# Inverting small blocks by substitution on VectorE inside the delta-rule loop of a two-layer trunk

## The diff under test

Levels 0, 1 and 2 are gone. The diagonal 8x8 blocks are inverted on VectorE: the products are masked and reduced to a table of 8 columns, one TensorE product spreads the rows of each block over its partitions, seven pairs of small operations substitute row by row, and the result is expanded to block-diagonal form. Levels 3, 4 and 5 stay as they were; level 6 works on 64x64 halves, with copies on ScalarE. The products are split: the first one, the 8x8 inverses and their turn for unit u+1 are done inside unit u, and level 6 of unit u in the beginning of unit u+1. A third set of operands (`ARt`, `BKt`) lies in X, so X is loaded again later. The loops over units are unrolled. Ahead of the loop: the norm of the keys takes exp(-0.5 ln) on ScalarE in place of a root there and a reciprocal on VectorE; the shift's first product goes from VectorE to ScalarE, as does the square of the decay; two products of the RG-LRU group and one sum go from GpSimd to VectorE. In the experts the combining product waits for the outputs of all experts but the last, not for the end of the row sums.

```diff
-            for u in range(1, 8):
-                rate_sigmoid(u)
...
             def key_norm(ft):
-                dve.wait_ge(kk_sq, (4, 4, 8, 8)[ft] - 1 + ft % 2)
-                v = ksq[:, ft, :]
-                step(nc.vector.tensor_scalar(v, v, 1e-12, None, ALU.max))
-                step(nc.vector.reciprocal(v, v))
-                nc.vector.tensor_tensor(kk[:, ft, :], kk[:, ft, :], v, ALU.mult).then_inc(kk_ready, 1)
+                dve.wait_ge(kk_sq, FT + ft + 1)
+                nc.vector.tensor_tensor(kk[:, ft, :], kk[:, ft, :], ksq[:, ft, :], ALU.mult).then_inc(kk_ready, 1)
...
-            pe.wait_ge(over_end, l + 1)
+            pe.wait_ge(m["out_ready"], EXPERTS * (l + 1) - 1)
...
+            def first_masks(u):
+                for h in range(2):
+                    dve.wait_ge(f_done, 3 * u + h + 1)
+                    step(nc.vector.tensor_tensor(heads(bdm, h), m4(bank[4 + h][:, :]), four(strict8[u % 2]), ALU.mult))
+                step(nc.vector.tensor_reduce(C8, bdm.rearrange("p a (b j) -> p a j b", j=8), AX.X, ALU.add))
+                nc.vector.tensor_tensor(R8, C8.unsqueeze(1).to_broadcast([P, 8, 8, 8]),
+                                        E8.unsqueeze(2).unsqueeze(3).to_broadcast([P, 8, 8, 8]), ALU.mult).then_inc(f_out, 1)
...
+            def block_inverse(u):
+                d, Tt = u % 2, Tb[u % 2]
+                step(nc.vector.tensor_copy(W8, E8.unsqueeze(1).to_broadcast([P, 8, 8])))
+                dve.wait_ge(f_done, 3 * u + 3)
+                for i in range(7):
+                    k, js = (i, slice(i + 1, 8)) if d == 0 else (7 - i, slice(0, 7 - i))
+                    row_ = m8(bank[6][:, k * 64:(k + 1) * 64])[:, :, js]
+                    step(nc.vector.tensor_tensor(S8[:, :, js], row_, W8[:, :, k:k + 1].to_broadcast([P, 8, 7 - i]), ALU.mult))
+                    step(nc.vector.tensor_tensor(W8[:, :, js], W8[:, :, js], S8[:, :, js], ALU.add))
...
+                    nc.vector.tensor_tensor(Tt[:, ps, 1, :].rearrange("p a (b j) -> p a b j", j=8),
+                                            W8[:, ps, :].unsqueeze(2).to_broadcast([P, 4, 16, 8]),
...
+            def unit(u):
...
+                ready(0, 1, 2)
+                level_masks(u, 3)
+                rest_masks(u, 0)
+                ready(3)
+                level_sums(u, 3)
+                rest_masks(u, 1)
+                ready(4)
+                rest_masks(u, 2)
+                level_masks(u, 4)
+                ready(5)
+                rest_masks(u, 3)
+                level_sums(u, 4)
+                if nxt is not None:
+                    first_masks(nxt)
+                level_masks(u, 5)
+                if nxt is not None:
+                    first_products_out(nxt)
+                    block_inverse(nxt)
+                level_sums(u, 5)
...
+            def last_z(u):
+                src, dst = HALF[u % 2], HALF[1 - u % 2]
+                pe.wait_ge(t_copied, copied(u) + (7 if u < UNITS - 1 else 5))
+                for p in range(8):
+                    mm = nc.tensor.matmul(bank[3][dst, p * HD:(p + 1) * HD], Mb[u % 2][src, p, 0, dst], Tb[u % 2][src, p, 0, src],
+                                          start=True, stop=True)
+                mm.then_inc(z_done, 1)
...
+            def unit(u):
+                prev = ((u - 1) // 2, (u - 1) % 2) if u else None
+                z(u, 3)
+                if u:
+                    last_z(u - 1)
+                    turn(*prev)
+                    last_t(u - 1)
...
+                rest_products(u, 0)
+                if u:
+                    rhs(*prev, 0)
+                    pe.wait_ge(t6_out, u)
+                t(u, 3)
...
+                rest_products(u, 1)
+                turn_level(u, 3)
+                if u:
+                    solve(*prev, 0)
...
+                rest_products(u, 2)
+                z(u, 4)
+                if u:
+                    outputs(*prev, 0)
...
+                rest_products(u, 3)
+                t(u, 4)
+                if u:
+                    rhs(*prev, 1)
...
+                if u < UNITS - 1:
+                    first_products(u + 1)
+                turn_level(u, 4)
+                if u:
+                    solve(*prev, 1)
...
+                z(u, 5)
+                if u:
+                    outputs(*prev, 1)
...
+                    spread_rows(u + 1)
+                t(u, 5)
+                if u < UNITS - 1:
+                    turn_blocks(u + 1)
+                turn_last(u)
```

More of the change, by code:

```diff
@@ L147, in trunk @@
         assert at == TT * D
+        bdm, _ = carve(XR, 4 * T, [8, P])
+        R8, _ = carve(XR, 4 * T, [8, 8, 8])
+        C8, at = carve(XR, 6 * T, [8, 8])
+        W8, at = carve(XR, at, [8, 8])
+        S8, at = carve(XR, at, [8, 8])
+        E8, at = carve(XR, at, [8])
+        assert at <= 7 * T
+        Z6, at = carve(XR, 7 * T, [8, HD])
+        assert at <= 8 * T
         ARt, BKt, Mb, Tb = [], [], [], []
@@ L157, in trunk @@
             assert at - (at0 if base is RT else 0) <= 8192 and at1 - at0 == 8192
+        v, at = carve(XR, 0, [TT, 2, P])
+        ARt.append(v)
+        v, at = carve(XR, at, [2, TT, P])
+        BKt.append(v)
+        assert at <= 4 * T
+        strict8 = [lvlmask[:, 1, 0, :], lvlmask[:, 0, 0, :]]
+        block8 = lvlmask[:, 0, 1, :]
         def row(name):
@@ L188, in trunk @@
         t_turned, t_copied = sem("t_turned"), sem("t_copied")
+        f_done, f_out, z6_out, t6_out = sem("f_done"), sem("f_out"), sem("z6_out"), sem("t6_out")
+        UNITS = 2 * FT
+        HALF = [slice(0, HD), slice(HD, P)]
+        copied = lambda u: 2 + 7 * u
+        full = lambda u, l, q: (6 + 7 * (u - 1) + 2 * (l - 3) + (l > 3) if u else 2 * (l - 3)) + q + 1
+        half = lambda u: 9 + 7 * u if u < UNITS - 1 else 7 + 7 * u
+        full_t = lambda u, l, q: 7 * u + 2 * (l - 3) + q + 1
+        half_t = lambda u: 7 * u + 7
+        m4 = lambda v: v.rearrange("p (k t) -> p k t", k=4)
+        m8 = lambda v: v.rearrange("p (k t) -> p k t", k=8)
         ident_ready, sst_zero, t_block, y_added = sem("ident_ready"), sem("sst_zero"), sem("t_block"), sem("y_added")
@@ L1237, in _ @@
             nc.gpsimd.memset(small[:, 56:57], 0.0).then_inc(consts_ready, 1)
+            for d in range(2):
+                for l in (1, 2):
+                    step(nc.gpsimd.tensor_tensor(lvlmask[:, d, 0, :], lvlmask[:, d, 0, :], lvlmask[:, d, l, :], ALU.add))
+            step(nc.gpsimd.tensor_tensor(block8, lvlmask[:, 0, 0, :], lvlmask[:, 1, 0, :], ALU.add))
+            step(nc.gpsimd.tensor_tensor(block8, block8, ident[:, :], ALU.add))
             pool.wait_ge(gemm_out, G_TILE[8] + 1)
@@ L1357, in key_roots @@
                 for ft in fts:
-                    act.wait_ge(kk_ss, ft + 1)
-                    nc.scalar.activation(ksq[:, ft, :], bank[KKB[ft]][:, :], ACT.Sqrt).then_inc(kk_sq, 1)
+                    act.wait_ge(kk_max, ft + 1)
+                    step(nc.scalar.activation(ksq[:, ft, :], ksq[:, ft, :], ACT.Ln))
+                for ft in fts:
+                    nc.scalar.activation(ksq[:, ft, :], ksq[:, ft, :], ACT.Exp, scale=-0.5).then_inc(kk_sq, 1)
             def exp_factors(ft, d):
@@ L1381, in _ @@
                     act.wait_ge(pad_free, j - 1)
+                if f >= 8:
+                    m = f - 8
+                    if j == FT:
+                        act.wait_ge(c0_ready, 1)
+                    nc.scalar.activation(wag if m == 12 else (rT, kT, vT)[m // 4][:, m % 4, :], src, ACT.Copy,
+                                         scale=c0[:, m:m + 1])
                 nc.scalar.activation(pad[:, j % 2, :, 2:2 + SEQ], src.rearrange("p (s t) -> p s t", s=NSEQ),
@@ L1454, in output_copies @@
                 ins.then_inc(ys_out, 1)
[L1456 to L1480, removed]
+            def turned_levels(u, first):
+                for q in range(2):
+                    act.wait_ge(t_turned, first + q + 1)
+                    nc.scalar.activation(Tb[u % 2][:, 4 * q:4 * q + 4, 0, :], m4(bank[q if first > copied(u) - 1 else 4 + q][:, :]),
+                                         ACT.Copy).then_inc(t_copied, 1)
@@ new lines, in block_turned, with last_turned @@
+            def block_turned(u):
+                turned_levels(u, copied(u - 1) + 4 if u else 0)
+            def last_turned(u):
+                src, n = HALF[u % 2], copied(u) + (6 if u < UNITS - 1 else 4)
+                act.wait_ge(t_turned, n + 1)
+                nc.scalar.activation(Tb[u % 2][src, :, 0, src], m8(bank[2][src, :]), ACT.Copy).then_inc(t_copied, 1)
+            def last_z(u):
+                dst = HALF[1 - u % 2]
+                act.wait_ge(z_done, half(u))
+                nc.scalar.activation(Z6[dst, :, :], m8(bank[3][dst, :]), ACT.Copy).then_inc(z6_out, 1)
@@ new lines, in last_t, with unit_copies @@
+            def last_t(u):
+                src, dst = HALF[u % 2], HALF[1 - u % 2]
+                act.wait_ge(t_done, half_t(u))
```

(248 more changed lines are left out.)

216 lines of the change are left out of this document (48 added, 168 removed).

## The computation

```python
def wkv_scan(r, w, k, v, kk, a, reverse):
    ...
    def step(state, inp):
        r_t, w_t, k_t, v_t, kk_t, a_t = inp
        sa = jnp.einsum('bhij,bhj->bhi', state, -kk_t)
        state = (state * w_t[:, :, None, :]
                 + sa[..., :, None] * (kk_t * a_t)[:, :, None, :]
                 + v_t[..., :, None] * k_t[:, :, None, :])
        y = jnp.einsum('bhij,bhj->bhi', state, r_t)
        return state, y
    state0 = jnp.zeros((B, H, N, N), jnp.float32)
    _, ys = lax.scan(step, state0, xs, reverse=reverse)
    return jnp.moveaxis(ys, 0, 1)
```

## The kernel as it stood

| what | value |
|---|---|
| median of 3 runs | 2089.51 us |
| profiled execution, its span | 2086.02 us, 2084.3 us |
| TensorE, VectorE, ScalarE busy over the span | 92%, 36%, 21% |
| stretch 100 to 217 us (ahead of the loop): TensorE, VectorE busy, clock | 100.18 us, 105.75 us, 0.92 |
| stretch 620 to 663 us (group norm): TensorE busy, clock | 21.26 us, 0.58 |
| TensorE idle ahead of the combining product of the first experts (L712, at 1252.58 us), released by VectorE | 3.75 us |

### Profiler output for the unedited kernel

How to read it: one execution, slowest core, us unless ns; L and a number is a source line. 1 busy time by engine, 2 the same in 40 slices (tenths; PEclk the granted TensorE clock), 3 DMA queues, 4 the chain that set the end, 5 groups by cost and what they waited for, 6 DMA issues and landing times.

```text
span 2084.3 us, 23940 instructions
## 1 busy us (share of the span) xinstructions
PE 1910.6 (92%) x9416; PEld 979.9 (47%) x9416; DVE 753.2 (36%) x1269; ACT 428.6 (21%) x896; POOL 89.9 (4%) x120
## 2 busy tenths in 40 slices
PE   6998899999975979999999998978988999999998
PEld 3433688888852533333333334467643333333333
DVE  3189666666634241111111134566223111111114
ACT  3263222222220111111111112244111111111111
POOL 3350000000000000000000010000000000000001
PEclk9998899999986979999999998978788999999999
DMA  8000100000022149999999986210024999999997
GB/s 275 2 0 0 41 1 1 0 0 0 1 81 111 66 166 407 429 428 429 428 430 428 428 348 242 81 41 1 1 81 185 418 430 428 429 429 429 429 429 291
DMA packets 68219, 460.79 MB, mean 221 GB/s; under 512 B 18700, under 2 KB 19846, under 8 KB 43590
## 3 DMA queue, kind: packets, MB, share of 16 engines
q1 hardware_dynamic: 56118, 435.90, 50.5%
q10 hardware_dynamic: 9744, 15.77, 2.0%
q0 software_dynamic: 2304, 8.39, 1.2%
HBM read 442.21 MB, written 17.83 MB: 221 GB/s over the span
## 4 chain that ended last, share of the span: by engine, by line
PE 77%; DVE 13%; ACT 4%; issue 2%; DMA 2%; POOL 0%; SPq 0%; DVEq 0%; ACTq 0%; POOLq 0%
PE bank L673 19%; PE bank L699 10%; PE bank L647 10%; PE bank L1912 4%; PE bank L895 3%; PE bank L1804 3%; PE bank L1920 3%; PE bank L974 3%; PE bank L2005 3%; PE bank L655 2%; ACT hT L425 2%; PE bank L1943 2%; PE bank L1928 1%; DVE ring L1728 1%; PE bank L960 1%
## 5 line engine op out<-in xcount | busy, mean ns | idle before, releaser
L673 PE MATMUL bank<-ring,arena 128*64 128x512 f32 x2048 | 450.4, 592 | 1.6 <-DVE arena L505 1.6
L572 DVE TENSOR_TENSOR arena<-arena,bank 64x512 f32<-64x512 f32 x64 | 68.3, 1067 | 626.0 <-ACT arena L433 625.9
L673 PEld LDWEIGHTS bank<-ring,arena 128*64 128x64 f32 x2048 | 146.8, 137 | 293.4 <-issue 291.3
L647 PE MATMUL bank<-arena 128*64 128x512 f32 x1024 | 235.8, 603 | 7.3 <-DVE arena L572 4.9
L699 PE MATMUL bank<-ring,arena 128*64 128x512 f32 x1024 | 237.6, 606 | 0.9 <-ACT arena L437 0.9
L1804 PE MATMUL bank<-hT,ring 128*128 128x512 f32 x336 | 148.6, 602 | 1.6 <-DVE hT L286 1.3
L647 PEld LDWEIGHTS bank<-arena 128*64 128x64 f32 x1024 | 74.2, 139 | 156.4 <-issue 129.9
L699 PEld LDWEIGHTS bank<-ring,arena 128*64 128x64 f32 x1024 | 68.7, 138 | 124.4 <-issue 123.1
L433 ACT ACTIVATE arena<-bank 64x512 f32<-64x512 f32 x64 | 37.9, 592 | 401.1 <-PE bank L673 401.1
L505 DVE TENSOR_TENSOR arena<-bank,gffn 128x512 f32<-128x512 f32 x64 | 44.3, 692 | 188.8 <-PE bank L655 188.8
L1912 PE MATMUL bank<-ring 128*128 128x128 f32 x768 | 101.2, 284 | 4.8 <-DVE ring L1723 3.9
(11 more groups left out here) (322 smaller groups left out, 2017.8 us busy)
## 6 DMA issues: line engine op xcount, KB each, us to landing
ring<-in_moe_w_gate_dram SPq DMA_DIRECT2D x64, 2048.0 KB, 10.4
ring<-in_moe_w_up_dram SPq DMA_DIRECT2D x64, 2048.0 KB, 15.1
ring<-in_moe_w_down_dram SPq DMA_DIRECT2D x64, 2048.0 KB, 12.6
expert_rows<-arena ACTq DMA_DIRECT2D x120, 128.0 KB, 8.2
ring<-in_rec_w_in_dram SPq DMA_DIRECT2D x5, 2048.0 KB, 13.3
ring<-in_att_w_in_dram SPq DMA_DIRECT2D x3, 2048.0 KB, 7.9
ring<-in_rec_w_out_dram SPq DMA_DIRECT2D x2, 2048.0 KB, 10.6
ring<-in_att_w_out_dram SPq DMA_DIRECT2D x2, 2048.0 KB, 19.8
```

The costliest lines, as they stand in the source:

```text
L572: nc.vector.tensor_tensor(hb[0:CAP, par, :].rearrange("s (f p) -> s p f", f=4), sg[0:CAP, par, :].rearrange("s (p f) -> s p f", f=4), bank ...
L647: mm = nc.tensor.matmul(bank[2][h * CAP:(h + 1) * CAP, :], onehot[:, par, t, :], xm[:, t, h * 512:(h + 1) * 512], start=(t == 0), stop=(t ...
L673: mm = nc.tensor.matmul(bank[par][k * CAP:(k + 1) * CAP, :], xg[:, par, c, :], W[k][:, c * FF:(c + 1) * FF], start=(c == 0), stop=(c == KC ...
```

## Measured

The kernel now needs 4.0% less time.

The changed kernel takes 2004.19 us (median of 4 runs, 2002.44 to 2005.06), the kernel before 2088.83 us in the same comparison: a ratio of 0.9596, 95% interval 0.9573 to 0.9618. The profiled execution took 2002.44 us, its span is 2000.6 us.

What follows compares the result with a forecast made beforehand. The prediction took TensorE to set the recurrence loop's pace and VectorE the chain ahead of it. Loop 64 us, less 3 for the tail, plus 12 ahead of the loop and 6 in the experts: 79 us, so 2010 us, range 1975 to 2045.

Steps and rivals of the forecast that it cites:

- TensorE's passes in the recurrence loop: Recurrence loop: TensorE sets the pace; halving z products, t products and turns takes about 10 us off it per unit.
- A unit at 37.5 us: Recurrence loop: a unit falls from 46.7 to 37.5 us, giving 64 us over seven units.
- TensorE's work at some 35 us: Recurrence loop, per unit: 31.5 us of passes removed, 16.4 us stay, top-level passes and a 0.9 us spreading product added.
- 3 us of waiting: Recurrence loop, per unit: TensorE's next turns wait for VectorE's substitution, which stands ahead of the last level's sum; 3 us allowed.
- the small products of the top level: Half-size top level in each unit: three added TensorE passes, estimated at about 1.3 us each.
- the way to the other side: Loop: waiting TensorE gets about 0.7 clock, 35 us become 50, a unit 53, kernel near 2115 us; slower given 0.04.
- First unit and tail: Loop's ends: the first unit's unhidden substitution about eats its own gain; the tail grows by 3 us.
- the four reciprocals: Ahead of the loop, where the chain is VectorE's: four reciprocals of 3.37 us go, counted as 12 us gained.
- the other moves "about cancel": Ahead of the loop: the remaining moves of work between engines about cancel, leaving 12 us from the reciprocals.
- The experts' combining product: Each expert layer: the combining product no longer waits 3.75 us for the rows, giving about 6 us.

## Review

### Why the prediction came out right, and where its steps did not

**The main cause: TensorE's passes in the recurrence loop.** The time fell by 85 us, forecast were 79. Of the traces' 83.7 us, 58.9 lie between the first unit's operands and the group norm; a unit, one pair of heads in one direction, went from 46.2 to 37.4 us. Leaving two levels out of the old inverse, with nothing else moved, brings a unit to 37.56 us by itself (the kernel to 2016.67 us), and takes TensorE's busy time in a unit from 44.7 to about 34.7 us. So fewer passes are enough for what the loop gained. The new order and the half-size top level are not needed to explain it; they were not tried alone.

**A unit at 37.5 us was forecast and 37.4 measured, but its parts were not.** The prediction put TensorE's work at some 35 us and 3 us of waiting on top (which makes 38, not the 37.5 that it went on with). With the substitution left out, the kernel took 1960.06 us and a unit 31.5 us, with TensorE busy nearly throughout at full clock: the work fell by 13 us, not 10. Three terms had been left out of the sum or put too high, and make up most of the difference: level 0's turn (9.6 us over the eight units, 1.2 us each, is gone too), the small products of the top level (three passes of 1.14 us at full clock for an estimate of 1.3 each), and the output products (about 1.5 us for the first half of the sequence where they took 2.4, after the change had put the two heads' products in turn). Against that stood a cost that was named only as the way to the other side, and not put in the sum: the clock. 31.5 us of work and 2.8 us of waiting leave 3.1 of the 37.4 us to it. The two errors of about 3 us cancelled, which was luck.

**The wait costs twice.** The wait for the substitution was forecast at 3 us, and measured at 2.4 us ahead of the turn of the 8x8 blocks and 0.4 us ahead of the next one. But behind it TensorE runs at 0.50 of its clock: the turn of the last half took 1.97 us and the next z 3.78 us, where the same kernel with TensorE's wait filled by useless products took 1.14 and 2.05 us and 2.7 us less per unit (1991.49 us in all). The mean clock in a unit was 0.91, not the 0.7 that would have made the kernel slower. The Trainium skill says in "TensorE: Matmul & The Clock Gate", section "What's actually happening", that a throttled clock is the default and that activity releases it; by that rule work of no use keeps the clock, and the trace of the filled kernel agrees with 1.00 in the whole unit. In sum the fourteen small operations of VectorE, 3.1 us, cost 37.4 - 31.5 = 5.9 us a unit.

**First unit and tail.** They were forecast to take 3 us from the loop's gain. Seven units at 8.8 us are 62 us and 58.9 came out, so 3 us are missing, but not only where they were sought: the second unit alone took 42.7 us (255.50 to 298.23), 5.3 more than each of the next five, with TensorE's clock at 0.50 from 255.5 to 268.4 us behind the waits ahead of it. No step had this; that the rest comes to 3 us is luck in part.

**Ahead of the loop 12 us were forecast for the four reciprocals and 11.1 measured, but by another way.** With the reciprocals put back in the new kernel (2011.39 us) the first unit's operands came only 0.9 us later, so 10.2 of the 11.1 us are there without their going. Two of the four are hidden behind TensorE's projection; the other two now stand behind the operands and delayed the first z by 7.3 us. The step that failed is that the other moves "about cancel": they gave the 10.2 us. The norms of two key tiles, 2 x (3.37 + 0.69) = 8.1 us of VectorE's work before, have moved behind the operands. The operations that leave VectorE (14.1 us) and come to it (14.2) do cancel, but some that stayed became faster: with GpSimd's work from 100 us to the operands down from 33.75 to 11.55 us, sixteen scans of VectorE took 12.8 us for 18.7 (0.84 us on average for 1.21, last section). How these share the 10.2 us was not tried, nor was the old kernel with only its reciprocals taken out. That 12 and 11.1 lie so close is luck.

**The experts' combining product** was forecast to give 6 us in two layers, by a wait of 3.75 us in each. To the attention's first product 2.9 us came: the product starts without the wait, but the sums that take it up (L621, 1181.23 us) still follow the rows' adding, which ends at 1179.97. In the second layer nothing came. There the wait had been 2.03 us even before, and TensorE's own 2.57 us between the products, for which the trace shows no wait, now set the start.

**What no step foresaw:** 9.6 us in the attention, whose code is the same. The 256 matmuls of its line L960 (after: L988) took 42.9 us before and 37.4 after. Over six profiles of this study the stretch from its value projection (L905, after L933) to the second router took 199.0 and 195.5 us (the old expert tail) and 190.8, 188.3, 188.6 and 195.5 us (the new one). In stretches of 20 us the clock was 0.76 to 0.83 before and 0.65 to 1.00 after. The same code with the same tail differs by up to 7.2 us, so a part of this gain may be chance; without the 9.6 us the traces would differ by 74 us, below the 79 forecast. What decides which of these products get the full clock was not tried.

### What to carry to other kernels

Where one engine is busy nearly all of a stretch, count what a change takes off that engine, and check it by leaving the work out, even if the output is then another: two levels left out showed at once that the passes were the price. A small serial chain on another engine can cost more than its own time if TensorE waits for it and the products behind run at the lower clock; here 3.1 us cost 5.9, and filling the wait gave 2.7 of them back. A total that comes out as forecast is no evidence for its terms: here two errors of 3 us a unit cancelled, and the 11 us ahead of the loop stood almost whole with the reciprocals put back.

### What the runs showed of the hardware

In the five units from 298 to 485 us, TensorE waited 2.4 to 2.6 us, turned the 8x8 blocks in 1.2 to 1.5 us and waited 0.2 to 0.5 us more; behind that its granted clock was 0.50 for between 5 and 6 us in each. The kernel before, with waits of at most 0.3 us each in its loop, stayed at 1.00, and so did the kernel before with two levels left out, which waited up to 1.6 us at a time.

VectorE's products took longer beside GpSimd's. Timeline before, ahead of the loop (start us, us, engine, line):

```profile
122.43 0.67 DVE L1592 TENSOR_TENSOR X<-X,ring 128x512 f32<-128x512 f32 x1
...
127.54 1.52 POOL L1254 TENSOR_TENSOR xn<-xn,ring 128x512 f32<-128x512 f32 x1
127.92 1.69 DVE L1592 TENSOR_TENSOR X<-X,ring 128x512 f32<-128x512 f32 x1
```

A product of VectorE that takes 0.67 to 0.69 us alone takes 1.69 us beside a product of GpSimd. The Trainium skill ("SBUF — State Buffer", section "Who interferes with whom") says that a VectorE instruction with two inputs in SBUF contends with a GpSimd instruction that reads SBUF; the trace agrees, with a mean of 1.21 us for the scans before and 0.84 after most of GpSimd's products had moved. No run separated this from the rest of the front.

VectorE's reduction of 128x1024 elements to 64 columns, whose inner index steps by 8, took 2.00 us; twice 128x512 in products takes 1.4 us. In the changed kernel it lies in the chain that TensorE's wait ends; with the substitution left out, TensorE waited for none of it.
